# Two projection blocks first: the front of a hybrid transformer layer on one core

## The edit

Projection blocks 4 and 3 (`OWN`) get a place of their own, are loaded ahead of all modulation blocks and are split first, ahead of the statistics of x. SC1 and SH1 blocks are then loaded and used in turn; after each pair two of the eight row-blocks of h are made (`scaled_h`). The products of blocks 4 and 3 are made by two row-blocks (`in_part`), each following the next pair of modulation blocks. The two modulation blocks that followed projection blocks 4 and 3 now follow blocks 2 and 5, and the small loads for the gating and the context are issued later.

```diff
+OWN = (("w_in", 4), ("w_in", 3))
...
-    steps = [("stat1", 0)]
+    steps = [("split", n) for n in range(len(OWN))] + [("stat1", 0)]
...
-    for s in (SC1, SH1):
-        for b in range(4):
-            ada(4 * s + b)
-            if len(behind) > 1:
-                turn()
-    steps.append(("split", 0))
-    turn()
-    steps.append(("split", 1))
+    for i in range(4):
+        ada(4 * SC1 + i)
+        ada(4 * SH1 + i)
+        turn()
+        turn()
+        steps.append(("scaled_h", i))
+        if i:
+            steps.append(("in_part", i - 1))
+    steps += [("split", len(OWN)), ("in_part", 3)]
...
-        if len(splits) + 1 < W_IN_BLOCKS:
+        if b == 4:
+            steps.append(("split", len(OWN) + 1))
+        elif b != 3 and len(splits) + 1 < W_IN_BLOCKS:
             steps.append(("split", len(splits) + 1))
...
-        ada(later.pop(0))
+        if b in (2, 5):
+            ada(later.pop(0))
+            turn()
+        if ("w_in", b) not in OWN:
+            ada(later.pop(0))
...
+    for n, b in enumerate(OWN):
+        out.insert(n, b)
...
+        own = A[:, 8192:8192 + len(OWN) * KD * BLK].rearrange("p (s k n) -> p s k n", s=len(OWN), k=KD)
...
+            def in_part(i):
+                (tokens_hi, tokens_lo), (dims_hi, dims_lo) = (split_weights(b) for b in OWN)
+                o = [opened(pe, b + (0,)) if i == 0 else bank[place[b + (0,)][0]] for b in OWN]
+                for k in (2 * i, 2 * i + 1):
+                    pe.wait_ge(h_ready, k + 1)
+                    for t in range(2):
+                        tt = slice(t * P, (t + 1) * P)
+                        products = [(h_hi[0][:, k, tt], tokens_hi[:, k, :]), (h_hi[0][:, k, tt], tokens_lo[:, k, :]),
+                                    (H_lo[:, k, tt], tokens_hi[:, k, :])]
+                        for n, (lhs, rhs) in enumerate(products):
+                            mm = pe.matmul(o[0][:, t * BLK:(t + 1) * BLK], lhs, rhs, start=(k == 0 and t == 0 and n == 0),
+                                           stop=(k == KD - 1 and n == 2), skip_group_check=True)
...
+                    for m in range(2):
+                        cc = slice(m * P, (m + 1) * P)
+                        products = [(dims_hi[:, k, cc], h_hi[0][:, k, :]), (dims_hi[:, k, cc], H_lo[:, k, 0:T]),
+                                    (dims_lo[:, k, cc], h_hi[0][:, k, :])]
...
-                elif kind == "column" and n == 4 * SH1 + 3:
-                    round_h(0)
+                elif kind == "scaled_h":
+                    round_h(0, (2 * n, 2 * n + 1))
...
+                elif kind == "column" and n // 4 in (SC1, SH1):
+                    modulation_part(n)
+                elif kind == "scaled_h":
+                    scale_h(0, (2 * n, 2 * n + 1))
```

More of the change, by code:

```diff
@@ L181, in blocks_of @@
             out.append((kind, b))
+    out = [b for b in out if b not in OWN]
+    for n, b in enumerate(OWN):
+        out.insert(n, b)
     waiting = [("ada", 4 * G2), ("ada", 4 * G2 + 1)]
@@ L188, in blocks_of @@
     second = [b for b in out[first:] if b not in waiting]
-    return out, [[b for b in out if b not in second], second]
+    return out, [[b for b in out if b not in second and b not in OWN], second]
 def row_slot(n):
@@ L220, in bank_uses @@
             ring((kind, n, 1))
+        elif kind == "in_part":
+            if n == 0:
+                for m, (matrix, b) in enumerate(OWN):
+                    put((matrix, b, 0), 6 + m)
+        elif (kind, n) in OWN:
+            pass
         elif kind == "w_in":
             ring((kind, n, 0))
+        elif kind == "column" and n // 4 in (SC1, SH1):
+            put(("mod_part", n), sections[n // 4])
         elif kind == "column":
@@ L244, in bank_uses @@
                 put((kind, j), (1, 2, 3, 7)[j])
-        elif kind in ("squares", "split", "context", "ctx_squares", "yn", "quarter", "scores"):
+        elif kind in ("squares", "split", "context", "ctx_squares", "yn", "quarter", "scores", "scaled_h"):
             pass
@@ L300, in build @@
         with ExitStack() as views:
+            view("below_own", 8192)
+            own_low = view("own_low", len(OWN) * KD * BLK)
+        with ExitStack() as views:
             view("below_yn", 2048)
@@ L338, in build @@
         WR = part(RING * KD * BLK, 24576).rearrange("p (s k n) -> p s k n", s=RING, k=KD)
+        own = A[:, 8192:8192 + len(OWN) * KD * BLK].rearrange("p (s k n) -> p s k n", s=len(OWN), k=KD)
+        own_lo = own_low[:, :].rearrange("p (s k n) -> p s k n", s=len(OWN), k=KD)
         WR_lo = ring_low[:, :].rearrange("p (s k n) -> p s k n", s=RING, k=KD)
@@ L387, in build @@
         place_hi = [t[:, :].rearrange("p (k n) -> p k n", k=KD) for t in (query_hi0, yn_low, query_hi2, query_hi3)]
-        weight_hi = [tile_hi[n % 2] for n in range(13)]
+        weight_hi = [tile_hi[0], out_hi3[:, :].rearrange("p (k n) -> p k n", k=KD)]
+        weight_hi += [tile_hi[(n + 1) % 2] for n in range(2, 13)]
         weight_hi += [t[:, :].rearrange("p (k n) -> p k n", k=KD) for t in (out_hi2, out_hi3)]
         weight_hi += [place_hi[n] for n in (0, 2, 3, 1, 0, 1, 0, 1)]
-        hi_free = [None, None] + splits[:W_IN_BLOCKS] + [("w_in", 10), ("w_in", 10)]
+        hi_free = [None, None, None, splits[0]] + splits[2:W_IN_BLOCKS] + [("w_in", 10), ("w_in", 10)]
         hi_free += [None, ("scores", HEADS * TB - 1), ("scores", HEADS * TB - 1), ("w_out", 3)]
@@ L436, in build @@
             sem, ("consts_in", "x_in", "ctx_in", "cols_in", "gating_in", "bias_in", "subkeys_in", "g2_row_in"))
+        own_full = [sem(f"own_full{n}") for n in range(len(OWN))]
         ring_full = [[sem(f"ring{r}_full{s}") for s in range(RING)] for r in range(2)]
@@ L490, in free_sem, with late, raw, low @@
             return bank_free[place[name][0]]
+        def late(block_name):
+            return block_name in rings[1]
+        def raw(block_name):
+            if block_name in OWN:
+                return own[:, OWN.index(block_name)]
+            return (WR2 if late(block_name) else WR)[:, ring_of[block_name] % RING]
+        def low(block_name):
+            if block_name in OWN:
+                return own_lo[:, OWN.index(block_name)]
+            return (WR2_lo if late(block_name) else WR_lo)[:, ring_of[block_name] % RING]
+        def landed(eng, block_name):
+            if block_name in OWN:
+                eng.wait_ge(own_full[OWN.index(block_name)], 16)
+            else:
+                n = ring_of[block_name]
+                eng.wait_ge(ring_full[late(block_name)][n % RING], 16 * (n // RING + 1))
         @block.sync
@@ L498, in _ @@
             for n, (matrix, b) in enumerate(blocks):
[L499 to L509, removed]
+                if (matrix, b) in OWN:
+                    sp.dma_start(raw((matrix, b)), sources[matrix][b]).then_inc(own_full[OWN.index((matrix, b))], 16)
+                else:
+                    slot, second = ring_of[(matrix, b)], late((matrix, b))
+                    if slot >= RING:
+                        old = place[last_read(rings[second][slot - RING])]
+                        sp.wait_ge(bank_full[old[0]], old[1] + 1)
+                    elif second:
+                        old = place[("attend", 3)]
+                        sp.wait_ge(bank_full[old[0]], old[1] + 1)
+                    sp.dma_start(raw((matrix, b)), sources[matrix][b]).then_inc(ring_full[second][slot % RING], 16)
+                if n == 2 * RING + 2:
                     sp.dma_start(C0, ctx_t).then_inc(ctx_in, 16)
-                if n == RING - 1:
+                if n == 2 * RING + 4:
                     sp.dma_start(sgb_row, rows[:, 0:SGU_G * P]).then_inc(gating_in, 16)
@@ L554, in weights @@
             def weights(block_name):
-                n, late = ring_of[block_name], block_name in rings[1]
-                pe.wait_ge(ring_full[late][n % RING], 16 * (n // RING + 1))
-                return (WR2 if late else WR)[:, n % RING]
+                landed(pe, block_name)
+                return raw(block_name)
             def split_weights(block_name):
@@ L565, in split_weights @@
                     pe.wait_ge(query_split, n - q0 - 2)
-                return weight_hi[n], (WR2_lo if block_name[0] == "w_q" else WR_lo)[:, ring_of[block_name] % RING]
+                return weight_hi[n], low(block_name)
             def contract3(o, lhs, rhs, ready=None):
@@ L602, in column @@
                 s, n = b // 4, ada_blocks.index(b)
-                o = opened(pe, ("mod", s)) if b % 4 == 0 else bank[place[("mod", s)][0]]
+                early = s in (SC1, SH1)
+                if early:
+                    o = opened(pe, ("mod_part", b))
+                else:
+                    o = opened(pe, ("mod", s)) if b % 4 == 0 else bank[place[("mod", s)][0]]
                 pe.wait_ge(mrow_ready, n + 1)
@@ L607, in column @@
                     mm = pe.matmul(o[:, c:c + 2], mrow[:, n % 2, m * P:(m + 1) * P], row_pick, start=True, stop=True)
-                if b % 4 == 3:
```

(79 more changed lines are left out.)

## The program it belongs to

```python
sh1, sc1, g1, sh2, sc2, g2 = jnp.split((jax.nn.silu(c) @ ada_w[l] + ada_b[l])[:, None, :], 6, axis=-1)
h = rmsnorm(x, norm1_g[l]) * (1.0 + sc1) + sh1
hc = rmsnorm(xc, norm1_g[l]) * (1.0 + csc1) + csh1
a_l, s_l, qkv_l = split_proj(h @ w_in[l])      # w_in: 1024 x 2816, 11 blocks of 256 columns
...
y = merge_heads(short_conv_mixer(...), spatial_gating_mixer(...), neighbourhood_attention(...), out_norm_g[l], w_out[l])
x = x + g1 * y
h2 = rmsnorm(x, norm2_g[l]) * (1.0 + sc2) + sh2
x = x + g2 * peer_ffn(h2, peer_wq[l], peer_subkeys[l], peer_u[l], peer_v[l])   # top-k experts out of 16,384
return rmsnorm(x, final_norm_g)
```

## Baseline

| what | value |
|---|---|
| median of 3 runs | 949.81 us (948.6 to 950.31) |
| the profiled execution | 952.36 us |
| its span in the profile | 950.5 us |
| TensorE products busy | 894.1 us (94%) |
| VectorE busy | 535.7 us (56%) |
| ScalarE busy | 298.3 us (31%) |
| moved by DMA | 292.74 MB, mean 308 GB/s |

### One profiled run, no edit

How to read it: one execution, slowest core, us unless ns; L and a number is a source line. 1 busy time by engine, 2 the same in 40 slices (tenths; PEclk the granted TensorE clock), 3 DMA queues, 4 the chain that set the end, 5 groups by cost and what they waited for, 6 DMA issues and landing times.

```text
span 950.5 us, 18102 instructions
## 1 busy us (share of the span) xinstructions
PE 894.1 (94%) x6850; PEld 839.8 (88%) x6850; DVE 535.7 (56%) x1037; ACT 298.3 (31%) x688; POOL 259.9 (27%) x239
## 2 busy tenths in 40 slices
PE   5799999789999999999998999999999999999995
PEld 3586998459798999989898989899999999999995
DVE  1456114757358967996454777778543333334347
ACT  2443223764633211112114898985000000000002
POOL 0000000330233033356452233354523232232320
PEclk9697999979999999999999999999999999999998
DMA  9764484104336489999999999989999999999993
GB/s 369 289 260 174 182 310 153 69 8 171 133 134 267 134 252 402 410 409 410 410 409 410 384 311 310 307 289 332 404 409 408 409 409 409 409 409 409 410 409 129
DMA packets 73984, 292.74 MB, mean 308 GB/s; under 512 B 9026, under 2 KB 9154, under 8 KB 67396
## 3 DMA queue, kind: packets, MB, share of 16 engines
q1 hardware_dynamic: 36868, 159.67, 43.7%
q0 software_dynamic: 28416, 100.78, 28.4%
q10 hardware_dynamic: 8640, 31.46, 8.3%
HBM read 290.72 MB, written 1.05 MB: 307 GB/s over the span
## 4 chain that ended last, share of the span: by engine, by line
PE 40%; DMA 28%; ACT 4%; DVE 4%; issue 3%; POOL 1%; ACTq 0%; DVEq 0%; SPq 0%
PE bank L831 27%; DMA last_row<-in_peer_v,row_expert 25%; PE bank L840 4%; DVE sum L1350 2%; DMA stage<-in_peer_u_t 2%; PE bank L574 1%; PE bank L575 1%; PE bank L576 1%; DMA A<-in_peer_v,row_expert 1%; PE bank L728 1%; PE bank L727 1%; PE bank L725 1%; ACT gate_buf L1131 1%; ACT gate_buf L1124 1%; PE bank L780 1%
## 5 line engine op out<-in xcount | busy, mean ns | idle before, releaser
L831 PE MATMUL bank<-A,stage 128*128 128x160 f32 x2048 | 291.1, 301 | 3.9 <-issue 3.0
L831 PEld LDWEIGHTS bank<-A,stage 128*128 128x128 f32 x2048 | 282.7, 191 | 6.8 <-issue 6.5
L887 PE MATMUL bank<-A,stage 128*128 128x160 f32 x2048 | 278.4, 299 | 0.0
L887 PEld LDWEIGHTS bank<-A,stage 128*128 128x128 f32 x2048 | 278.2, 190 | 0.0
L1350 DVE SCALAR_TENSOR_TENSOR sum<-A,row_gate,sum 128x1024 f32<-128x1024 f32 x81 | 104.0, 1284 | 133.2 <-DMA A<-in_peer_v,row_expert 128.0
L1631 POOL DMA_INDIRECT A<-in_peer_u,row_expert x80 | 92.7, 1159 | 145.2 <-DVE row_dot L1337 135.8
L1631 POOL DMA_INDIRECT A<-in_peer_v,row_expert x84 | 83.4, 992 | 165.6 <-DVE sum L1350 147.2
L1337 DVE CUSTOM_DVE_ANT_0 A<-A 128x1024 f32<-128x1024 f32 x80 | 97.3, 1222 | 40.6 <-DMA A<-in_peer_u,row_expert 37.9
L1170 ACT ACTIVATE A<-bank 128x480 f32<-128x480 f32 x1 | 0.6, 571 | 276.3 <-PE bank L887 276.3
L1109 ACT ACTIVATE A<-bank 128x160 f32 (+1 forms) x88 | 26.7, 304 | 161.6 <-PE bank L831 141.1
L576 PE MATMUL bank<-h_hi,ring_low 128*128 128x256 f32 x256 | 72.8, 284 | 0.0
(11 more groups left out here) (235 smaller groups left out, 1245.4 us busy)
## 6 DMA issues: line engine op xcount, KB each, us to landing
stage<-in_peer_u_t SPq DMA_DIRECT2D x128, 512.0 KB
stage<-in_peer_v SPq DMA_DIRECT2D x68, 512.0 KB
stage<-in_peer_v ACTq DMA_DIRECT2D x60, 512.0 KB
A<-in_ada_w SPq DMA_DIRECT2D x24, 1024.0 KB, 7.3
A<-in_w_in SPq DMA_DIRECT2D x11, 1024.0 KB, 4.9
A<-in_w_q SPq DMA_DIRECT2D x8, 1024.0 KB, 6.1
A<-in_w_out SPq DMA_DIRECT2D x4, 1024.0 KB, 7.0
stage<-in_bias_mask SPq DMA_DIRECT2D x1, 2048.0 KB, 12.0
```

The costliest lines, as they stand in the source:

```text
L831: mm = pe.matmul(o, stage[j][:, k * P:(k + 1) * P], H2[:, k, 0:ND], start=(k == 0), stop=(k == KD - 1))
L887: mm = pe.matmul(bank[b][:, n * ND:(n + 1) * ND], stage[c % SLOTS][:, m * P:(m + 1) * P], A3[:, c, :], start=(c == 0 and n == 0), stop=(c ...
```

## Timing with the edit

Run time went up by 1.9%.

The changed kernel takes 967.66 us (median of 4 runs, 966.31 to 971.09) against 950.06 us before (948.6 to 952.52): 17.6 us slower, ratio 1.0188 (95% interval 1.0164 to 1.0211). The forecast was 943.8 us. The profiled execution has a span of 964.5 us, 14.0 us more than before. It is the shortest of the four runs (966.31 us), while the profiled execution before (952.36 us) lies at the upper end of its runs, so the traces show 14.0 of the 17.6 us.

The account below looks back on a forecast made before the run. Up to about 51 us the start was taken to bound itself, loads first, then TensorE. Ending its backlog at 45.7 instead of 51.5 us should gain about 6 us and pass through, giving 943.8 us, range 940 to 948.5.

Parts of the forecast that it names:

- The front: Kernel start: splits leave the chain, products hide behind loads; projection blocks 4 and 3 end near 45.7 instead of 51.5 us.
- Its worth: Gain from the earlier end of projection blocks 4 and 3, 51.5 - 45.7: about 6 us.
- The failed step: Behind the start: the gain of about 6 us passes through, with TensorE busy 11.34 of 11.50 us.
- The strongest way to slower: Start: gaps between small blocks keep half clock, row-blocks end near 52, later wait; about 952 us (slower by over 0.2%: 0.09).

## Looking back

### Why the prediction was wrong

The main cause of the measured 17.6 us is two stalls of TensorE, of 7.83 and 8.92 us, at columns that the change put directly behind their own modulation blocks; ScalarE copies the row only after the work that stands ahead in its order. With these columns one projection block later the kernel took 951.57 us in place of 967.66; with the columns left in place and the copies put ahead of the context rounding and the weight split, in ScalarE's and VectorE's order, 952.11 us; and the move of the two modulation blocks alone, put on the kernel before, took 967.17 us against 950.24.

The Trainium skill, "TensorE: Matmul & The Clock Gate", section "Architectural detail: the array is 16× 32×32, not 1× 128×128", states that ScalarE and VectorE take their queues strictly in order. The trace agrees: the row's bank was full near 64.9 us, and its copy of 0.36 us ran at 72.31, behind five microseconds of context rounding and a split of 1.89 us.

Point by point:

- The front. Forecast: the splits leave the chain ahead of h, the first group of products runs at half clock, the rest at full clock, and projection blocks 4 and 3 are through near 45.7 us in place of 51.5. This held, and was on the safe side: half clock up to 27.39 us, full clock after it, and the last of these products over at 43.56 in place of 53.01 (which holds the modulation block between the two, 1.0 us, that the forecast left aside). The prediction does not show how its terms give 45.7; what was mis-sized here was on the side of the gain.
- Its worth. Forecast: about 6 us. Two kernels that both have the stalls differ by 5.5 us: 967.17 us with the moved modulation blocks and the old front, 961.72 with the new front too and the bank of the first query block as before. With the stalls taken out less is left of it, as told below.
- The failed step: "it should pass through, since TensorE stays busy from there". The busy share was read from a stretch of the kernel before (11.34 of 11.50 us), whose order of steps the change does not keep. Before, a projection block of about 6 us lay between a modulation block and its column, and ScalarE's late copy was hidden behind it: a copy 5.7 us after its product cost TensorE a wait of 0.16 us. The sum has no term for the two moved modulation blocks. They are equal work for TensorE in another place; they are not equal in what TensorE has to wait for, and the waits were 7.83 and 8.92 us.
- A term that was missing: the results of projection blocks 4 and 3 leave the turn of the PSUM banks, so that the first query block, 200 us later, waits 4.94 us for a bank that ScalarE still reads. With only the bank put back the kernel took 961.72 us, 5.9 us less than with the change as it is.
- The strongest way to slower was forecast as a clock that stays at half in the front, with about 952 us. It did not come: the granted clock was 0.89 from 22 to 38 us and 1.00 from 38 to 43. The clock did fall, to 0.59 on the mean of the first stall's window, but there as a consequence: with the columns one projection block later it was 1.00 in the same window.

From the kernel before to the changed one, the move alone adds 16.9 us, the new front takes 5.5 off, and the bank adds 5.9. These three differences share their end points, so they sum to the whole by construction; that they do is no evidence that nothing else is in it. The parts also depend on each other: with the columns later the bank is worth 3.4 us, not 5.9.

With the columns later and the bank put back the kernel took 948.15 us, 2.1 us below before, and not the 5 to 6 that the front is worth beside the stalls. So the lead does not pass through even without the two stalls, and the traces show a part of the reason. With only the columns later, the front is 8.2 us ahead at the statistics of the context (52.86 against 61.07 us) but only 1.6 us at modulation block 14 (104.54 against 106.17). From 52.8 to 104.5 TensorE is busy 46.73 of 51.7 us, before from 61.0 to 106.1 it is busy 43.70 of 45.1, at granted clocks of 0.90 and 0.89: 3.0 us are the work of the two moved blocks, and 3.6 us are more idle time, 5.0 us against 1.4. Of the 5.0 us, 3.8 are waits at columns and 1.1 a modulation block's wait for VectorE. What would remove them, and how much of them the late loads make, was not tried.

### What to carry to other kernels

A step that is moved in a list shared by all engines moves in each engine's order. Before calling it equal work, ask for each engine what the step will then stand behind, and which work covered its latency in the old place: here 0.36 us of copying held TensorE for 8 us, because a projection block no longer lay between the product and the turn. A busy share read from the old order says nothing of waits that the new order makes. And where buffers are handed out by a running turn, taking two uses out shifts every later one; look at where the far ones land.

### What the runs showed of the hardware that was not expected

A stall costs more than its length. After a wait of 7.83 us TensorE's modulation block took 1.93 us in place of 1.07, and the granted clock of the next 10 us was 0.70; after the wait of 4.94 us at the first query block, products started 0.21 us apart in place of 0.12 until about 266.3 us, at a granted clock of 0.50.

A wait is not the only thing that such a fall follows. In the kernel before, the granted clock was 0.50 from 84 to 92 us, with TensorE busy for 8.00 of 8.00 us and no wait longer than 1.4 us in the 40 us ahead: there it made the small products of the gating and, from 89.24, a modulation block. With the columns one projection block later the clock in the gating was 0.52 (76.7 to 84 us); in the changed kernel, with the stalls and with the gating in nearly the same place as before, the stretch from 84 to 92 had 0.80. So a part of what the stalls cost in clock seems to come back here; how much was not measured.
